# One matmul with ones per norm in place of two, and an eighth square added on VectorE

**Trace summary.** How to read it: one execution, slowest core, us unless ns; L and a number is a source line. 1 busy time by engine, 2 the same in 40 slices (tenths; PEclk the granted TensorE clock), 3 DMA queues, 4 the chain that set the end, 5 groups by cost and what they waited for, 6 DMA issues and landing times.

```text
span 2775.6 us, 46546 instructions; the slowest of 8 cores (2759.1 to 2775.6 us)
## 1 busy us (share of the span) xinstructions
PE 2690.8 (97%) x14954; PEld 1315.0 (47%) x14954; DVE 1667.7 (60%) x2778; ACT 1260.3 (45%) x3159; POOL 387.2 (14%) x755
## 2 busy tenths in 40 slices
PE   6999999999998999999998999999999899999998
PEld 2545554555554555555553444444444544444443
DVE  5676536866387644676637676356653865367653
ACT  3366523466256642356623365323652554135641
POOL 2111101111101111111111111101111011111110
PEclk9999999999998999999999999999999999999999
DMA  6744443354423444434446545535445255544553
GB/s 137 137 63 68 66 73 66 58 77 64 67 43 58 69 70 64 69 58 73 70 65 172 90 74 77 75 57 88 76 75 74 49 78 75 89 65 65 88 87 114
DMA packets 116075, 213.99 MB, mean 77 GB/s; under 512 B 13440, under 2 KB 32000, under 8 KB 115072
## 3 DMA queue, kind: packets, MB, share of 16 engines
q0 software_dynamic: 102240, 185.64, 44.2%
q1 hardware_dynamic: 13600, 25.38, 2.8%
HBM read 384.27 MB, written 12.29 MB: 143 GB/s over the span
## 4 chain that ended last, share of the span: by engine, by line
PE 92%; DMA 3%; DVE 3%; issue 1%; ACT 1%; SPq 0%; POOL 0%; DVEq 0%; ACTq 0%; POOLq 0%
PE PS L759 59%; PE PS L770 29%; PE PS L792 2%; DMA WR<-wstream 1%; DVE H L1051 1%; DMA X<-xT 1%; PE PS L821 1%; DMA POOLSC<-xT 0%; DVE X L1089 0%; ACT L885 0%; SPq L1290 0%; PE PS L785 0%; DMA X<-xsT 0%; PE PS L801 0%; PE PS L783 0%
## 5 line engine op out<-in xcount | busy, mean ns | idle before, releaser
L759 PE MATMUL PS<-H,WR 128*128 128x512 bf16 (+1 forms) x9280 | 1761.5, 349 | 28.1 <-DMA WR<-wstream 12.8
L759 PEld LDWEIGHTS PS<-H,WR 128*128 128x128 bf16 x9280 | 831.5, 98 | 917.9 <-issue 67.0
L770 PE MATMUL PS<-IN,WR 128*128 128x512 bf16 (+1 forms) x4480 | 849.4, 347 | 0.6 <-DVE IN L1162 0.6
L1179 POOL DMA_DIRECT2D WR<-wstream x710 | 375.0, 531 | 2311.5 <-PE PS L759 1466.4
L770 PEld LDWEIGHTS PS<-IN,WR 128*128 128x128 bf16 x4480 | 401.4, 98 | 424.1 <-issue 1.8
L1015 DVE SCALAR_TENSOR_TENSOR T<-G,PV,T 128x512 f32<-128x512 f32 (+1 forms) x520 | 347.6, 668 | 300.8 <-ACT T L905 275.3
L1018 DVE SCALAR_TENSOR_TENSOR T<-G,PV,T 128x512 f32<-128x512 f32 (+1 forms) x520 | 349.4, 672 | 56.3 <-DVE T L1015 2.7
L904 ACT COPY G<-PS 128x512 f32<-128x512 f32 (+1 forms) x440 | 230.3, 523 | 326.4 <-PE PS L759 325.8
L1087 DVE TENSOR_TENSOR X<-PS,X 128x512 f32<-128x512 f32 (+1 forms) x264 | 159.0, 604 | 317.0 <-PE PS L770 310.6
L1127 DVE TENSOR_TENSOR IN<-PS,T 128x512 bf16<-128x512 f32 (+1 forms) x440 | 266.2, 607 | 134.5 <-PE PS L759 92.4
L912 ACT ACTIVATE T<-T 128x512 f32<-128x512 f32 (+1 forms) x440 | 250.3, 570 | 199.9 <-DVE T L1018 196.9
(11 more groups left out here) (110 smaller groups left out, 809.1 us busy)
## 6 DMA issues: line engine op xcount, KB each, us to landing
WR<-wstream POOLq DMA_DIRECT2D x576, 256.0 KB, 4.1
WR<-wstream POOLq DMA_DIRECT2D x128, 224.0 KB, 3.6
yT<-X SPq DMA_DIRECT2D x32, 256.0 KB, 2.2
X<-xT SPq DMA_DIRECT2D x16, 256.0 KB, 7.2
WR<-wstream POOLq DMA_DIRECT2D x4, 1024.0 KB, 9.4
IN<-xT SPq DMA_DIRECT2D x14, 256.0 KB, 8.6
STF<-st_f SPq DMA_DIRECT2D x1, 1496.0 KB, 12.4
o_f<-STF SPq DMA_DIRECT2D x1, 1496.0 KB, 10.0
```

The source lines that it names most:

```text
L759: ins = e.matmul(PS[:, d["place"], 0:n], lhsT=wv[:, k, :], rhs=H[:, k, t0:t0 + n], start=k == 0, stop=k == KC - 1)
L770: ins = e.matmul(PS[:, d["first"].info["place"], 0:n], lhsT=wv[:, k - d["lo"], :], rhs=INNER[t][:, k, :], start=k == 0, stop=k == d["nk"] - 1)
L1179: e.dma_start(out=WR[:, lo:lo + a].rearrange("p (a b) -> p a b", a=2), in_=wstream[:, src:src + a].rearrange("p (a b) -> p a b", a=2)).the ...
```

**Old kernel.**

| what | value |
|---|---|
| time, median of 3 runs | 2778.35 us (2777.75 to 3120.31) |
| the profiled execution | 2777.13 us, span of the slowest core 2775.6 us |
| spans of the 8 cores | 2759.1 to 2775.6 us |
| TensorE busy | 2690.8 us (97%) |
| VectorE busy | 1667.7 us (60%) |
| ScalarE busy | 1260.3 us (45%) |

**Reference program.**

```python
D_MODEL = 1024; DEPTH = 4; EPS = 1e-6
def rmsnorm(x, g):
    xf = x.astype(jnp.float32)
    y = xf * lax.rsqrt(jnp.mean(xf * xf, axis=-1, keepdims=True) + EPS)
    return (y * g.astype(jnp.float32)).astype(x.dtype)
...
for i in range(DEPTH):
    h = rmsnorm(x, g_mix[i])
    ...  # token mixer i % 3: short convolution, chunked gating, pooling
    x = x + y
    h = rmsnorm(x, g_ffn[i])
    y, st = conv_ffn(h, ffn_prev[i], f_w_up[i], f_conv[i], f_conv_b[i], f_w_down[i])
    x = x + y
return rmsnorm(x, g_final), ...
```

**Change tried.** The eighth square goes into one of the two buffers for squares in place of the row of H. VectorE adds it as the others; now this eighth addition writes bf16, to H's chunk 7, and the seventh stays in the float32 accumulator. One matmul with ones reads that row. The scheduler's estimate for the piece on TensorE is halved, and the high priority of the last addition passes from the seventh to the eighth. The plain norms stay as they were.

```diff
--- before.py
+++ after.py
@@ -200,18 +200,18 @@
         sqs = []
         for c in range(KC):
             s = self.add("sq", key + (c,), "act", self.cost(t, 0.55, 0.23), after=[src[c], behind], rank="lastsq" if c == 7 else "sq",
-                         takes="sq" if 0 < c < 7 and not plain else None, signals=("sq",), c=c, t=t, name=name, pi=pi,
+                         takes="sq" if c and not plain else None, signals=("sq",), c=c, t=t, name=name, pi=pi,
                          behind=behind, src=src[c].kind, skey=src[c].key, plain=plain)
             sqs.append(s)
             if c == 0:
                 last = s
-            elif c < 7 and not plain:
-                last = self.add("acc", key + (c,), "dve", self.cost(t, 0.7, 0.3), after=[last, s, both if c == 6 else None],
-                                rank="lastacc" if c == 6 else "acc", gives=s, signals=("acc",), c=c, t=t, pi=pi, name=name)
+            elif not plain:
+                last = self.add("acc", key + (c,), "dve", self.cost(t, 0.7, 0.3), after=[last, s, both if c == 7 else None],
+                                rank="lastacc" if c == 7 else "acc", gives=s, signals=("acc",), c=c, t=t, pi=pi, name=name)
         if plain:
             self.add("stat", key, "pe", 8 * 0.2158, after=sqs[:6], late=sqs[6:], takes="st", signals=("grp",), t=t, plain=plain)
         else:
-            self.add("stat", key, "pe", self.cost(t, 0.43, 0.12), after=[last, s], takes="st",
+            self.add("stat", key, "pe", self.cost(t, 0.2158, 0.06), after=[last], takes="st",
                      signals=("grp",), t=t, plain=plain)
 
     def norm(self, pi, name, t, goff, where):
@@ -779,10 +779,8 @@
                                            stop=c == KC - 1)
                         ins.then_inc(S["grp"], 1)
                         continue
-                    w.wait_ge("acc", O.count("acc", "acc", *p.key, 6))
-                    e.matmul(PS[:, d["place"], 0:n], lhsT=ONES[:, :], rhs=H[:, 6, t0:t0 + n], start=True, stop=False)
-                    w.wait_ge("sq", O.count("sq", "sq", *p.key, 7))
-                    e.matmul(PS[:, d["place"], 0:n], lhsT=ONES[:, :], rhs=H[:, 7, t0:t0 + n], start=False,
+                    w.wait_ge("acc", O.count("acc", "acc", *p.key, 7))
+                    e.matmul(PS[:, d["place"], 0:n], lhsT=ONES[:, :], rhs=H[:, 7, t0:t0 + n], start=True,
                              stop=True).then_inc(S["grp"], 1)
                 elif p.kind == "bv":
                     wv = weights(p, KC)
@@ -870,10 +868,8 @@
                         dst = H[:, c, t0:t0 + n]
                     elif c == 0:
                         dst = ACC[:, t0:t0 + n]
-                    elif c < 7:
+                    else:
                         dst = SQ[d["place"]][:, 0:n]
-                    else:
-                        dst = H[:, 7, t0:t0 + n]
                     e.activation(out=dst, in_=src, func=AF.Square).then_inc(S["sq"], 1)
                 elif p.kind == "rsq":
                     rs = root(d["where"], t)
@@ -1032,10 +1028,10 @@
                         w.wait_ge("sq", O.count("sq", "sq", *p.key[:3], 0))
                     else:
                         w.wait_ge("acc", O.count("acc", "acc", *p.key[:3], c - 1))
-                    if c == 6 and d["name"] == "f2" and t == 2:
+                    if c == 7 and d["name"] == "f2" and t == 2:
                         w.wait_ge("grp", O.count("grp", "cg", d["pi"], 2, "cg", 7, t))
                     acc = ACC[:, t0:t0 + n]
-                    dst = acc if c < 6 else H[:, 6, t0:t0 + n]
+                    dst = acc if c < 7 else H[:, 7, t0:t0 + n]
                     e.tensor_tensor(out=dst, in0=acc, in1=SQ[s.info["place"]][:, 0:n], op=ALU.add).then_inc(S["acc"], 1)
                 elif p.kind == "nrm":
                     c = d["c"]
```

**Outcome.** Run time went up by 0.55%.

| | time, median (lowest to highest), us | runs |
|---|---|---|
| before | 2780.14 (2777.75 to 3120.31) | 5 |
| after | 2793.72 (2791.83 to 3170.86) | 5 |

The ratio is 1.0055, with a 95% interval of 1.0035 to 1.0074: 15 us slower (10 to 21). In most sets of runs here some executions are disturbed and take 2860 us or more; a median is that of all executions of a set, while a ratio, and the difference in us read from it, is of the others alone. The profiled execution took 2793.72 us, with cores from 2777.7 to 2792.2 us.

The account below looks back on a forecast made before the run. The prediction took TensorE, busy 97% of the span, to set the pace. From 2778.4 us it took 7.5 us for matmuls removed and added 3 us for bare norms: 2774 us, range 2764 to 2786 us.

Parts of the forecast that it names:

- within 2% as forecast: Whole kernel: chance 0.96 of a time within 2%, 0.01 of faster by over 2%, 0.03 of slower by over 2%.
- the count of bare norms: First norm, last one and two or three at pass and layer boundaries taken as uncovered: 3 us back.
- the 0.8 us put at a norm that nothing covers: Road from last square to root at an uncovered norm: 0.69 us of addition and about 0.1 us handing over.
- TensorE sets the pace and VectorE has room at 60%: Where the change acts, TensorE is busy 97% of the span with 92% of the chain; VectorE, at 60%, has room.
- 24 us of additions lie off the path: One VectorE addition per norm, 0.69 us for 512 columns: some 24 us in all, claimed off the path.
- One matmul less: One ones-matmul fewer in 41 norms: 7.0 us for 32 wide ones, a little for nine narrow; 7.5 us taken.
- the new order moves the sum by several us either way: Whole order of work generated anew, seventh addition at lower priority, eighth square waiting for a buffer: several us either way.
- The strongest way to slower: TensorE bare at all 41 norms: 33 us back against 7.5 saved, some 2803 us; no chance of its own given.

**Why the prediction was wrong.**

The forecast was 2774 us, 2764 to 2786; the kernel took 2793.72 us against 2780.14 (ratio 1.0055, 1.0035 to 1.0074), within 2% as forecast, but 15 us slower where the sum was 4.5 us less.

The main cause: the eighth addition, 0.69 us on VectorE, stands between the last square and the ones-matmul in far more norms than were counted as uncovered, and TensorE waits for it, or for an order of work that is built around it. With the order of before kept on every engine and only this addition put in and one matmul per norm taken out, the kernel took 2794.77 us against 2778.86 (ratio 1.0057, 1.0039 to 1.0074), as slow as the change itself, and TensorE's idle time ahead of the ones-matmuls rose from 26.2 to 39.9 us. In the changed kernel's own order that idle time hardly rose (28.4 us), and the price stands in TensorE's other waits: in the mean of the eight cores for VectorE's products, which the next matmuls read, 15.4 us against 6.6 before, and for chunks that the norm scales, 28.6 against 24.2.

- The step that failed is the count of bare norms, those whose longer road from the last square to the root nothing else covers: the first, the last and two or three others, 3 us back in all. In the old order TensorE stopped for the addition in 26 of the 41 norms, where it had 9 stops ahead of the ones-matmuls before. There the addition costs 16 us net of the 4 us that the matmul gives back (below), thus some 20 us, an estimate; over 41 norms that is 0.5 us each, more than half of the 0.8 us put at a norm that nothing covers. That another lane has matmuls to do does not cover a norm; they must also stand ahead of the norm's matmul in TensorE's queue. In one norm, followed through the kernel before and this one in the same order of work, the place of that matmul in the queue came 0.49 us after the end of the square, and with the addition its input was ready only after 1.01 us; TensorE idled 0.36 us with matmuls of another lane behind it in the queue.
- That TensorE sets the pace and VectorE has room at 60% was right as a mean and misled as a price. The conclusion that 24 us of additions lie off the path failed too: the same additions put in so that no matmul of a norm waits for them still cost about 9 us (2784.67 and 2787.65 us, two single times, against 2775.1 to 2779.24), and TensorE's waits for VectorE's products rose from 5.5 to 9.4 us. In the norm that was followed VectorE had this norm and another lane's products in one queue: it idled 0.70 us for the eighth square and then added for 0.69 us, and the taps of a convolution, which had begun 0.02 us after the square's start, began 1.41 us after it; the product behind them came late, and TensorE stopped 0.50 us for it.
- The gain may have been mis-sized as well. One matmul less was put at 7.5 us, from 0.22 us each; leaving the second matmul out, with nothing added, gave 4 us (2774.68 us against 2778.71, ratio 0.9986, 0.9974 to 0.9998). The interval, 0.6 to 7.2 us, does not exclude the 7 us of pace, so a half is the middle value and no more. In the change itself TensorE's busy time fell by 2.9 us only on the slowest core.
- That the new order moves the sum by several us either way was right in size and wrong in being even. The builder, given the longer road, did put other matmuls ahead of the norm's, but this was not free: its order with the old work (seven additions, two matmuls) took 2786.34 us (ratio 1.0031, 1.0018 to 1.0044), +9 us. There TensorE waits less ahead of the ones-matmuls and more for products and scaled chunks, 5 us more in all, and the rest is longer busy time with the same matmuls. A small disturbance of the order, by the changed estimate of the sum over partitions alone, cost nothing (2778.19 against 2778.86 us).
- So the sum for the changed kernel is +9 us for the order, +11 us of TensorE's idle time for the addition put into it (86.8 us in all with it, 75.6 without it in the same order, means of the eight cores), -4 us for the matmul: +16 us, against 15 measured (10 to 21). It adds parts from different runs and is good to a few us, so the agreement proves little.
- No term of the forecast stood for TensorE's granted clock, 0.9893 before and 0.9874 after in the mean of the eight cores. This has at most some 5 of the 15 us, an estimate from those shares of the span, and may well follow from the added stops; that was not tried.
- The strongest way to slower, TensorE bare at all 41 norms, named the right mechanism at 33 us and was given too little weight. The shortage of buffers for squares, tried by letting the eighth square do without one, left the kernel at 2788.44 us (ratio 1.0041, 1.0025 to 1.0057); it is not the main cause, and a share of up to some 4 us stays open. How the 9 us of the order split over the layer edges was not tried.

**What to carry to other kernels.**

Where an engine is 97% busy, as here, what a change adds to another engine is priced by the road between two pieces of the busy one, and not by the other engine's mean load. Before calling a wait covered, look in the timeline at how long after its input a dependent matmul starts: where that was less than what was to be added (0.49 us against 0.69 us and the handing over), the queue stopped there, with matmuls standing behind it. Look in the other engine's queue, too, at what stands behind the added piece while that waits for its own input. And a builder that plans with estimates should be asked for its plan with the longer road: its new order is part of the change's price.

**What was not expected of the hardware.**

Work whose result no matmul waits for was not free on an engine at 60%: 38 additions of at most 0.69 us, 26 us at most, cost some 9 us of the span (two single times). About half of that shows in TensorE's longer waits for the products that stood behind them in VectorE's queue. And TensorE's busy time did not fall with its work: with 41 matmuls of 7 us of pace taken away it was 2687.2 us against 2687.3 in the mean of the cores with all records, while its granted clock went from 0.9893 to 0.9874.
